# Input tiles of a decoder layer loaded on the weights' queue and scaled one by one, with all weight low parts on VectorE

### What is the reference?

```python
xp = layer_norm(x_prompt, ln0_w, ln0_b)          # (1, 512, 1024)
xs = layer_norm(x_sample, ln0_w, ln0_b)          # (8, 8, 1024)
mkv = (mem_prompt @ w_mem_kv[l]).reshape(bp, MEM_LEN, 2, MX_HEADS, MX_HEAD_DIM)   # (1, 256, 1024) @ (1024, 1024)
...
proj = x @ lw['w_in']                            # every branch starts from the normalized x
```

### What does the change do?

- The five tiles of `x` are loaded on SyncE's queue, between the weight units 1, 2 and 3, and no longer on ScalarE's.
- Statistics, reciprocal and scaling are done tile by tile, spread over the `mem` units, where before one square root and one reciprocal served all five tiles.
- The transposes of memory tokens and of `x` alternate between two pairs of PSUM banks.
- The first `mem` unit goes through its high-times-high products first, and waits for the low parts after them (`first_mem`).
- GpSimd makes no weight low parts any more: units 4 to 9 go to VectorE.
- ScalarE makes the high part of `x`; VectorE's low part of it (`x_lo`) becomes a step of its own, placed later.

The diff, without the declaration of the semaphore `x_hi_done`:

```diff
@@ -234,13 +234,13 @@
 def schedule():
-    steps = [("init",), ("memx", 0), ("x_load",), ("split_hi", 0), ("split_lo", 0), ("memx", 1)]
+    steps = [("init",), ("memx", 0), ("memx", 1), ("split_hi", 0), ("split_lo", 0)]
     steps += [("split_hi", 1), ("split_lo", 1)]
     seen = set()
     number = {}
     beside, beside_keys = {}, {}
-    def out(key, late=None, extras=()):
+    def out(key, late=None, extras=(), between=()):
         left, extras = [], list(extras)
@@ -249,6 +249,7 @@
                 seen.add(u)
                 if u + 2 < len(UNITS) and (UNITS[u + 2][0] != "ffn_out" or UNITS[u][0] == "ffn_out"):
                     (left if late == "all" else steps).append(("split_hi", u + 2))
+                    steps.extend(between)
                     (left if late else steps).append(("split_lo", u + 2))
                 steps.extend(extras)
                 extras = []
@@ -320,14 +321,17 @@
         steps.extend(left)
         state["pos"] += 1
+    ahead = {0: [("stat", 0)], 1: [("rstd0", 0), ("scale0", 0), ("stat", 1)], 2: [("rstd0", 1), ("scale0", 1)],
+             3: [("stat", 2), ("rstd0", 2)], 4: [("stat", 3), ("rstd0", 3)], 5: [("stat", NBLK)]}
+    behind = {3: [("x_lo", 0), ("scale0", 2)], 4: [("x_lo", 1), ("scale0", 3)], 5: [("x_lo", 2)],
+              6: [("x_lo", 3)], 7: [("x_lo", NBLK)]}
     for idx in range(8):
-        out(("mem", idx, 0))
+        out(("mem", idx, 0), between=ahead.get(idx, ()), extras=behind.get(idx, ()))
         if idx:
             steps.append(("turn_mem", idx - 1))
-        steps += {0: [("setup",)] + [("stat", t) for t in range(NBLK)],
-                  1: [("stat", NBLK), ("rstd0",)] + [("scale0", t) for t in range(NBLK + 1)],
-                  3: [("ln0", 0)], 4: [("ln0", 1)], 5: [("ln0", 2)], 6: [("ln0", 3)],
-                  7: [("ln0", NBLK), ("bounds",)]}.get(idx, [])
+        steps += {0: [("setup",)], 5: [("rstd0", NBLK), ("scale0", NBLK)], 7: [("bounds",)]}.get(idx, [])
+        if 2 <= idx <= 6:
+            steps.append(("ln0", idx - 2))
     steps.append(("turn_mem", 7))
     out(("sq", 0, 0))
@@ -438,6 +442,7 @@
 NRAW, NHI = 4, 3
 S0_, S1_, T0_, T1_, V_ = 3, 4, 5, 6, 7
 MEAN_BANK = (V_, T1_)
+TURN_BANKS = ((T0_, T1_), (S0_, S1_))
 SUM_NO = {}
 for _s in SCHEDULE:
     if _s[0] == "mean" and not _s[-1] and _s[-2] is False:
@@ -778,7 +783,7 @@
             return UNITS[u][2] * UNITS[u][4] // P
-        EARLY_UNITS = range(4, 10)
+        EARLY_UNITS = range(0)
         POOL_UNITS = [*EARLY_UNITS]
         VECTOR_UNITS = [u for u in range(len(UNITS)) if u not in POOL_UNITS]
@@ -850,12 +855,14 @@
                     return
                 bank = take(main_bank(key), "out", *key)
                 if kind == "mem":
-                    saved(pe, "memx", 1, 0)
-                    saved(pe, "memx", 1, 1)
+                    pe.wait_ge(mem_hi_done, 4)
                 elif kind[:2] != "up" and kind not in ("o", "fg", "fu", "y"):
                     pe.wait_ge(x_lo_done, 5 if half else 3)
                 parts = OUTS[key]
                 n = MEM if kind == "mem" else TH
+                if key == ("mem", 0, 0):
+                    first_mem(bank, parts)
+                    return
                 for i, (u, tile, k) in enumerate(parts):
                     if (key, i) in Y_TURNS:
                         turn_y(*Y_TURNS[key, i])
@@ -885,6 +892,24 @@
                             sample_values(BESIDE[key], KT * half + i)
                         else:
                             sample_state_out(BESIDE[key], i, len(parts))
+
+            def first_mem(bank, parts):
+
+                u = parts[0][0]
+                pe.wait_ge(w_hi, u + 1)
+                for _, tile, k in parts:
+                    pe.matmul(bank[:, 0:MEM], hi_of_unit(u)[:, tile, :], MH[:, k, :], start=(k == 0), stop=False)
+                saved(pe, "memx", 0, 0)
+                saved(pe, "memx", 0, 1)
+                saved(pe, "memx", 1, 0)
+                saved(pe, "memx", 1, 1)
+                for _, tile, k in parts:
+                    pe.matmul(bank[:, 0:MEM], hi_of_unit(u)[:, tile, :], ML[:, k, :], start=False, stop=False)
+                lo_split(pe, u)
+                for _, tile, k in parts:
+                    mm = pe.matmul(bank[:, 0:MEM], lo_of_unit(u)[:, tile, :], MH[:, k, :], start=False,
+                                   stop=(k == KT - 1))
+                mm.then_inc(out_ready, 1)
             y_parts = [[0, 0] for _ in TOKENS]
@@ -1219,17 +1244,17 @@
                         pe.wait_ge(ident_in, 16)
                     pe.wait_ge(memx_in[t], 16)
                     for i in range(2):
-                        bank = take(T0_ + i, "memx", t, i)
+                        bank = take(TURN_BANKS[t][i], "memx", t, i)
                         for k in range(4):
                             mm = pe.transpose(bank[:, P * k:P * k + P],
                                               MX[t][:, P * (4 * i + k):P * (4 * i + k) + P], IDENT[:])
-                    mm.then_inc(memT_ready, 1)
+                        mm.then_inc(memT_ready, 1)
                 elif what == "ln0":
                     t = rest[0]
                     n = TOKENS[t][1]
                     pe.wait_ge(x_scaled, t + 1)
                     for i in range(2):
-                        bank = take(T0_ + i, "xT", t, i)
+                        bank = take(TURN_BANKS[t % 2][i], "xT", t, i)
                         for k in range(4):
                             mm = pe.transpose(bank[:, P * k:P * k + n],
                                               XS[t][0:n, P * (4 * i + k):P * (4 * i + k) + P],
@@ -1320,6 +1345,9 @@
                     unit_used(sp, u - NRAW)
                 for dst, src in unit_source(u):
                     sp.dma_start(dst, src).then_inc(raw_in[u % NRAW], 16)
+                for i in {1: (0,), 2: (1,), 3: (2, 3, 4)}.get(u, ()):
+                    src = a["x_sample"] if i == NBLK else a["x_prompt"][P * i:P * i + P, :]
+                    sp.dma_start(XS[i][0:TOKENS[i][1], :], src).then_inc(xs_in[i], 16)
             w_ffn = a["w_ffn_in"].rearrange("(k p) n -> p k n", p=P)
             sp.wait_ge(mix_split, 2 * KT)
             for q in range(PAIRS):
@@ -1780,21 +1808,20 @@
                     act.activation(LBT[:, 0:8], LBT[:, 0:8], ACT.Exp).then_inc(lb_exp, 1)
                 elif what == "memx":
                     t = rest[0]
-                    act.wait_ge(memT_ready, t + 1)
                     for i in range(2):
+                        act.wait_ge(memT_ready, 2 * t + i + 1)
                         copy(MH[:, 4 * i:4 * i + 4, P * t:P * t + P],
-                             BANK[T0_ + i][:, :].rearrange("p (k t) -> p k t", k=4)).then_inc(mem_hi_done, 1)
+                             BANK[TURN_BANKS[t][i]][:, :].rearrange("p (k t) -> p k t", k=4))\
+                            .then_inc(mem_hi_done, 1)
                 elif what == "init":
                     act.wait_ge(dve_step, 1)
                     step(act.activation(BNR[:, 0:1], EPS[:, 0:1], ACT.Sqrt))
-                elif what == "x_load":
-                    for i in range(5):
-                        src = a["x_sample"] if i == NBLK else a["x_prompt"][P * i:P * i + P, :]
-                        act.dma_start(XS[i][0:TOKENS[i][1], :], src).then_inc(xs_in[i], 16)
                 elif what == "rstd0":
-                    act.wait_ge(x_var, 1)
-                    act.activation(BNR[:], BNV[:, :, 1], ACT.Sqrt, bias=EPS[:, 0:1]).then_inc(x_std, 1)
+                    t = rest[0]
+                    n = TOKENS[t][1]
+                    act.wait_ge(x_var, t + 1)
+                    act.activation(BNR[0:n, t:t + 1], BNV[0:n, t, 1:2], ACT.Sqrt, bias=EPS[0:n, 0:1]).then_inc(x_std, 1)
                 elif what == "ln0":
                     t = rest[0]
                     t0, n = TOKENS[t]
@@ -1803,11 +1830,15 @@
                         act.wait_ge(x_lo_done, t - 1)
                     if t == 0:
                         saved(act, "vec")
+                    bank = TURN_BANKS[t % 2][1]
                     for k in range(KT // 2, KT):
                         ins = act.activation(XT[t % 2][:, k, 0:n],
-                                             BANK[T1_][:, P * (k % 4):P * (k % 4) + n], ACT.Identity,
+                                             BANK[bank][:, P * (k % 4):P * (k % 4) + n], ACT.Identity,
                                              scale=vec["ln0_w"][:, k:k + 1], bias=vec["ln0_b"][:, k:k + 1])
-                    ins.then_inc(bank_free[T1_], 1)
+                    ins.then_inc(bank_free[bank], 1)
+                    saved(act, "xT", t, 0)
+                    saved(act, "xT", t, 1)
+                    copy(XH[:, :, t0:t0 + n], XT[t % 2][:, :, 0:n]).then_inc(x_hi_done, 1)
                 elif what == "turn_mem":
                     idx = rest[0]
                     n_turn[0] += 1
@@ -2273,8 +2304,9 @@
                     for i in range(2):
```

(36 more changed lines are left out.)

### What does the profiler show before the change?

How to read it: one execution, slowest core, us unless ns; L and a number is a source line. 1 busy time by engine, 2 the same in 40 slices (tenths; PEclk the granted TensorE clock), 3 DMA queues, 4 the chain that set the end, 5 groups by cost and what they waited for, 6 DMA issues and landing times.

```text
span 1064.7 us, 20907 instructions
## 1 busy us (share of the span) xinstructions
PE 1015.5 (95%) x8486; PEld 975.8 (92%) x8486; DVE 701.0 (66%) x1148; ACT 452.6 (43%) x872; POOL 159.4 (15%) x242
## 2 busy tenths in 40 slices
PE   6899999999999999999999989899999999999994
PEld 6799888988999998889999988799999999999994
DVE  5832466446778789746646687888888886632447
ACT  3533455443445554225222265545555455411221
POOL 2613000012065454510000120000000000000004
PEclk9899999999999999999999998999999999999997
DMA  9447211236322222442322453024233242323432
GB/s 273 101 130 240 60 53 48 60 91 199 109 72 69 61 62 60 126 123 69 91 80 80 139 157 81 21 81 117 82 99 100 80 113 82 108 77 94 127 104 93
DMA packets 167454, 106.73 MB, mean 100 GB/s; under 512 B 12072, under 2 KB 161248, under 8 KB 167344
## 3 DMA queue, kind: packets, MB, share of 16 engines
q1 hardware_dynamic: 161584, 85.01, 28.3%
q0 software_dynamic: 5120, 18.03, 5.3%
q10 hardware_dynamic: 656, 2.36, 0.6%
HBM read 99.42 MB, written 6.95 MB: 100 GB/s over the span
## 4 chain that ended last, share of the span: by engine, by line
PE 77%; DVE 12%; ACT 4%; issue 3%; DMA 3%; POOL 1%; SPq 1%; DVEq 0%; POOLq 0%; ACTq 0%
PE bank L874 13%; PE bank L875 12%; PE bank L876 12%; PE bank L967 7%; PE bank L969 7%; PE bank L970 7%; PE bank L924 3%; PE bank L922 3%; PE bank L923 3%; DMA w_raw<-in_w_mem_kv 1%; DMA sample_state<-in_state_in 1%; ACT w_hi L1542 1%; DVE decay_q L2196 1%; ACT probs L1591 1%; PE bank L990 1%
## 5 line engine op out<-in xcount | busy, mean ns | idle before, releaser
L874 PE MATMUL bank<-x_lo,w_hi 128*128 128x288 f32 x864 | 265.1, 307 | 4.9 <-ACT w_hi L1542 3.0
L875 PE MATMUL bank<-x_hi,w_lo 128*128 128x288 f32 x864 | 256.4, 297 | 0.0
L876 PE MATMUL bank<-x_hi,w_hi 128*128 128x288 f32 x864 | 256.3, 297 | 0.0
L874 PEld LDWEIGHTS bank<-x_lo,w_hi 128*128 128x128 f32 x864 | 164.5, 190 | 13.8 <-issue 11.3
L875 PEld LDWEIGHTS bank<-x_hi,w_lo 128*128 128x128 f32 x864 | 164.3, 190 | 0.1
L876 PEld LDWEIGHTS bank<-x_hi,w_hi 128*128 128x128 f32 x864 | 163.9, 190 | 0.0
L789 DVE TENSOR_TENSOR w_lo<-w_raw,w_hi 128x1024 fp32r<-128x1024 f32 x82 | 102.3, 1251 | 64.2 <-ACT w_hi L1542 63.9
L1542 ACT ACTIVATE w_hi<-w_raw 128x1024 fp32r<-128x1024 f32 x88 | 92.5, 1054 | 60.7 <-PE bank L876 38.6
L967 PE MATMUL bank<-x_sum_lo,pair_hi 128*128 128x288 f32 x320 | 94.9, 296 | 6.1 <-DVE hidden L1978 2.6
L970 PE MATMUL bank<-x_sum_hi,pair_hi 128*128 128x288 f32 x320 | 94.5, 295 | 0.0
L789 DVE TENSOR_TENSOR w_lo_out<-w_raw_out,w_hi_out 128x1024 fp32r<-128x1024 f32 (+1 forms) x30 | 35.2, 1178 | 70.1 <-ACT w_hi_out L1542 69.8
(11 more groups left out here) (341 smaller groups left out, 2495.7 us busy)
## 6 DMA issues: line engine op xcount, KB each, us to landing
w_raw<-in_w_in SPq DMA_DIRECT2D x46, 512.0 KB, 3.9
up_weights<-in_w_ffn_in SPq DMA_DIRECT2D x20, 512.0 KB, 4.0
gate_weights<-in_w_ffn_in SPq DMA_DIRECT2D x20, 512.0 KB, 5.1
w_raw_out<-in_w_ffn_out SPq DMA_DIRECT2D x20, 512.0 KB, 3.9
w_raw<-in_w_o SPq DMA_DIRECT2D x14, 512.0 KB, 4.0
w_raw<-in_w_mem_kv SPq DMA_DIRECT2D x8, 512.0 KB, 5.4
mem_ring<-in_mem_k_s POOLq DMA_DIRECT2D x8, 512.0 KB, 5.0
mem_ring<-in_mem_v_s POOLq DMA_DIRECT2D x8, 512.0 KB, 4.1
```

What stands on the lines that cost most here:

```text
L874: pe.matmul(bank[:, 0:n], wh, lo, start=(i == 0), stop=False)
L875: pe.matmul(bank[:, 0:n], wl, hi, start=False, stop=False)
L876: mm = pe.matmul(bank[:, 0:n], wh, hi, start=False, stop=(i == len(parts) - 1))
```

### How fast was the old version?

| | before |
|---|---|
| time, median of 3 runs | 1064.52 us (1064.05 to 1071.06) |
| the profiled execution's own time | 1066.48 us |
| its span | 1064.7 us |
| TensorE matmuls busy (PE) | 1015.5 us, 95% |
| VectorE busy (DVE) | 701.0 us, 66% |
| ScalarE busy (ACT) | 452.6 us, 43% |
| GpSimd busy (POOL) | 159.4 us, 15% |
| mean granted TensorE clock | 0.983 of full speed |

### What was predicted before the run?

Only the first 53 us change, with VectorE the new limit: 10 us of TensorE waits and slow matmuls removed, 3.5 us lost again, 6.5 us gained. Forecast 1058.0 us, range 1053.0 to 1063.0 us.

### Faster or slower?

Run time went up by 1.3%.

The changed kernel is slower: 1078.39 us, median of 8 runs (1074.01 to 1085.94), beside 1064.88 us for the kernel before in 8 runs (1062.67 to 1071.06). The ratio is 1.0134, with a 95% interval of 1.0092 to 1.0176. The profiled execution took 1079.14 us and its span is 1077.3 us, 12.6 us more than before. The changed kernel's eight runs fall into two groups, five at 1074 to 1079 us and three at 1085 to 1086 us, so the median is read beside the start of the first projection.

The account below looks back on a forecast made before the run.

Parts of the forecast that it names:

- 6.5 us won: Start of the first projection: net gain after losses, starting near 46 us, not 52.7 us, and carried to the end.
- GpSimd's low parts only as work that goes to VectorE: Stage before the first projection: six low parts of 1.23 us come to VectorE, 7.4 us.
- five casts of 0.69 us "or less": VectorE before the first projection: five casts of 0.69 us or less leave it.
- 3.5 of the 10 us: Before the first projection: 10 us of TensorE waits and slow matmuls removed, 3.5 us lost again waiting for low parts.
- waits of 2 us for the weights' low parts: Memory units 6 to 8: TensorE waits 2 us at a time for low parts behind VectorE's work on later tiles.
- the 46 us of the forecast: First projection: forecast to start near 46 us, not 52.7 us.
- the 0.7 to 1.2 us estimated: VectorE's scaling of an input tile without GpSimd: 0.7 to 1.2 us, against 2.0 us each in the block.
- 2.7 us forecast: First memory unit: about 2.7 us removed, as it now begins with high parts.
- the wait of 4.82 us: Before the second tile's transposes: TensorE's 4.82 us wait for VectorE's block of scalings, forecast to be removed.
- The forecast's strongest rival: TensorE before the first projection: each wait lowers its clock, losing 2 to 4 us, giving 1067 us; no separate chance.

### Why was the prediction wrong?

**The outcome.** The forecast was 1058.0 us, 6.5 us won; 13.5 us were lost (1078.39 us for 1064.88 us). The main cause is two side effects of about equal size in the first 62 us, 5.2 and 5.1 us by the timelines, both of which the forecast put at nothing: GpSimd's loads moved 47 us earlier and delayed the weights, and a step that went to ScalarE made it and VectorE wait for each other. Undone one by one in the changed kernel they gave 1069.41 and 1070.78 us; undone together, with all else of the change left in, 1066.29 us, a ratio to the kernel before of 1.0002 (0.9976 to 1.0028). The medians' single gains, 9.0 and 7.6 us, add up to more than the 12.1 us won together; the changed kernel's times spread over 12 us, so the sizes are taken from the timelines.

**First side effect: freeing GpSimd moved its loads.** The forecast took GpSimd's low parts only as work that goes to VectorE. They were also what held back the loads of the cached keys, values and masks, 1312 KB (1.34 MB), which come next on GpSimd: issued from 54.6 us on before, from 7.7 us on after. In the first 20 us the core's DMA already moved 299 GB/s before the change and 291 GB/s after it, so these 1.34 MB ahead of the weights are worth about 4.5 us, as an estimate. That is what was seen: with these loads moved early in the kernel before, and nothing else, the high part of the fourth weight unit, 512 KB of the memory tokens' weights, began at 26.03 us for 21.64 us and the kernel took 1069.81 us for 1064.92 us; with them delayed in the changed kernel, the third unit's began at 15.39 us for 19.86 us and the kernel took 1069.41 us. In the profile of the changed kernel, ScalarE waited 15.0 us in three waits for weights.

**It is not the shared queue.** The nearest rival, the input tiles in front of the weights on one queue, fell: with the tiles back on ScalarE's queue, and the loads still early, the third unit was early and the fourth late, the first projection started at 62.06 us for 62.17 us, and the kernel took 1081.40 us; with both side effects undone the tiles still stood on the weights' queue, and nothing was lost. The Trainium skill states in "Trainium Kernel Development and Optimization", section "Key Constraints", that DMAs issued from SyncE, ScalarE and GpSimd run on the same 16 DMA engines and interleave. This trace agrees: moving 2.36 MB to another queue moved the projection by 0.1 us, while delaying 1.34 MB moved it by 5.3 us. What the shared queue costs once the loads are late was not run.

**Second side effect: the cast that left VectorE became a link between two queues.** The forecast counted the high parts of the input tiles as five casts of 0.69 us "or less" that leave VectorE, and gave them no price on ScalarE. (Two of the five took 0.83 and 1.23 us, beside GpSimd's low parts.) On ScalarE each full tile takes 1.06 us, and it stands ahead of the next weight unit's high part while it waits up to 2.51 us for VectorE's normalizing. As VectorE has the weight's low part ahead of the next tile's normalizing, the two engines wait for each other in turn, 6.63 us per memory unit. At the end the copies of the last memory unit stand behind it too, and TensorE waits 4.61 us. With the tile's high part placed behind the weight's, which gave 1070.78 us, the stretch from the fifth weight unit's high part to the first projection took 27.5 us for 32.6 us, whether GpSimd's loads were early or delayed; it was 26.9 us in the kernel before.

**VectorE as the new limit.** The forecast had VectorE's extra work give back 3.5 of the 10 us, in waits of 2 us for the weights' low parts. Waits of that size came, 2.09, 2.10 and 2.26 us, but for the scaled input tiles, which stand behind the low parts on VectorE; for low parts it waited 0.22 us in all, and that at the third unit. The size agreed by luck. Nor was VectorE the limit in the changed kernel: it was busy 12.89 of the 15 us from 35 to 50 us, and the ring set the pace. It became the limit once the ring was opened, at 14.82 of 15 us, and at 14.66 us with both side effects undone. That kernel is level with the kernel before, so the 6.5 us of gain would not have come even without the side effects. The 3.5 us are the term that was mis-sized: with both undone the first projection starts at 51.69 us, 0.85 us earlier than before the change and not at the 46 us of the forecast, so about 9 of the 10 us are given back. Most of that lies where VectorE has no idle time, from 25.5 to 49.8 us; a part lies ahead of it, where ScalarE still waits 4.24 us for the fifth unit's weights. No run made VectorE's work lighter alone, so its own share stays open.

**What held.** A scaling beside an idle GpSimd takes 0.81 us, inside the 0.7 to 1.2 us estimated; five in a block beside GpSimd's low parts took 2.0 us each. With the low parts on GpSimd again, in the changed kernel, the scaling beside them took 2.64 us, and the kernel 1070.51 us, no better than with the loads delayed alone. The Trainium skill says in "GPSIMD Engine Reference", section "Specifications", that GpSimd shares its SBUF interfaces with VectorE, with contention for VectorE instructions in a 2-port mode or with two SBUF inputs. The 2.64 us for 0.81 us agree with the sharing; in which mode the scaling ran no run here shows. The first memory unit began 3.1 us earlier, of 2.7 us forecast, and the wait of 4.82 us went. And a shift of the first projection was carried to the end and grew: the projection started 9.6 us later, the transposes of the cached keys, which came 38.5 us behind it before the change, 11.0 us later, and the span ended 12.6 us later. What added the last 1.6 us no run separates.

**The way to the other side.** The forecast's strongest rival was that new waits lower TensorE's clock. Part of it came: behind the 3.19 us wait the granted clock was 0.58 from 20 to 25 us, for most of that stretch the lower of its two levels, 1.2 GHz, so that the third unit's matmuls took 0.41 us for 0.28, and behind the 4.61 us wait it was 0.68 from 60 to 65 us, where the projection's first matmuls took 0.44 us for 0.29. The waits of 2.1 to 2.3 us between them left it at 1.00 from 35 to 55 us; but with GpSimd's loads delayed a wait of 2.09 us stood ahead of a clock of 0.72 from 35 to 40 us, so the length of a wait alone did not decide it. The clock was not what made the loss: the two engines' ring took its 6.63 us per memory unit where TensorE ran at 1.00.

### What carries over to other kernels?

Work that is taken off an engine also took up time there: list what stands behind it on that engine, above all transfers, and ask what they will meet when they start earlier. A step that is moved to another engine enters that engine's order, so look at what stands behind it there and whether its own input comes from an engine that waits for that very work. When both are in place, ask of the most loaded engine how much of the stage is its own busy time; in this kernel no order of steps could win more than what that left.

### What did the runs show of the hardware that was not expected?

TensorE's clock also differed between profiled runs far from the change. With the input tiles back on ScalarE's queue the granted clock was 0.87 from 450 to 470 us and 0.62 from 470 to 490 us; in the changed kernel's run it was 1.00 in both stretches. The first projections had started within 0.11 us of each other in the two, and the spans were 1084.4 and 1077.3 us. The mean granted clock of the changed kernel's 8 executions ran from 0.969 to 0.986. What lowers it there stays open; nothing was run to find out.

The early loads held up the issuing of the weights as well. SyncE took 9.01 us to issue two input tiles of 512 KB in the changed kernel, where a weight unit just ahead of them took 0.44 us, and issued the fifth weight unit at 18.51 us. With GpSimd's loads delayed the same two issues took 4.57 us, and the fifth unit was issued at 15.04 us. What holds an issue up no run shows.

A high part of 128x1024 elements took ScalarE 1.06 us, the same rounding took VectorE 0.69 us; the move to the less busy engine made the step longer by half.
